# A hybrid trunk on eight cores: the queue order of the even mixer taken from a table of places

## What was changed

Every nominal time of the even mixer's stages is taken out of the stage functions, which now yield nothing. A new wrapper, `placed`, gives each step its time from a table, AT for tiles 1 to 16 (relative to STEP * i) and AT0 for the sample tile. Places within one stage never fall, so the steps of a generator stay in their order; what changes is how the stages of different tiles are interleaved on an engine. A step's work, its waits and its tiles are as before. Steps that load w_out move from the start generator of the GpSimd queue to the end of pool_c of tile 0, and the three start generators get a time ahead of all others. For equal times the order of the generator list decides, and that list is now alphabetical by stage. AT0 is shown in part, and of the some 90 edited yields a few stand for all.

```diff
@@ @@
 NT = 17
 STEP = 40.0
-SHIFT = 8.0
...
+def placed(name, i, steps):
+
+    for _, t in zip(steps, (AT if i > 0 else AT0).get(name, ())):
+        yield STEP * i + t
...
+AT = {
+    "act_a": (-9.12, 6.28, 8.10, 11.18, 14.67, 15.81, 18.97, 20.06),
+    "act_a2": (18.25, 21.78, 21.78, 26.65, 30.03, 31.22, 33.10, 39.03, 40.10, 40.30, 40.30),
+    "act_b": (62.63, 69.89, 73.50, 75.97, 75.97, 75.97, 76.00, 79.15, 79.78, 79.96, 80.03, 80.03, 81.77, 82.38, 86.12, 86.27, 86.49, 86.49,
+              86.64, 86.67),
+    "act_c": (90.55, 91.34, 98.18, 98.51, 99.08, 100.93),
+    "act_d": (107.26, 119.43),
+    "dve_a": (-1.56, 9.59, 10.61, 14.53, 15.80, 23.12),
+    "dve_a2": (21.86, 23.95, 26.95, 27.83, 27.90, 28.37, 29.22, 32.48),
+    "dve_b": (63.55, 64.00, 65.23, 66.53, 67.61, 67.61, 67.61, 68.17, 68.17, 69.40, 71.81, 76.43, 76.43, 76.43, 79.54, 80.19, 80.19, 80.19,
+              80.19, 85.60, 85.60, 85.85, 86.69, 86.69, 87.29),
+    "dve_c": (87.63, 90.22, 90.22, 90.22, 92.03, 95.13, 96.06, 99.59),
+    "dve_d": (99.66, 104.85, 107.98, 114.33, 114.46, 115.38, 117.14, 119.12),
+    "pe_a": (0.93, 5.32, 5.32, 5.32, 5.32, 5.45, 6.03, 6.03, 6.03, 6.03, 7.16, 7.86, 9.77, 10.42, 11.00, 11.21, 11.21, 11.21, 11.74, 13.79,
+             14.04, 15.57, 16.79, 16.79),
+    "pe_a2": (21.29, 21.76, 25.29, 28.04, 28.27, 29.35, 38.94, 39.28, 39.89),
+    "pe_b": (59.63, 63.79, 64.81, 64.81, 65.11, 66.21, 66.22, 66.22, 66.58),
+    "pe_c": (86.34, 86.66, 86.66, 90.70, 92.00, 92.96, 95.27, 95.34, 95.34, 96.56, 97.56, 97.56),
+    "pe_d": (113.00, 115.19, 117.53, 118.28, 118.28),
+    "pe_l": (68.62, 68.62, 70.95, 70.95, 72.07, 72.22, 76.51, 78.16, 78.48, 79.11, 79.11, 80.14, 82.13, 83.88, 84.80, 84.80, 84.80, 85.47),
+    "pool_a": (-9.81, -2.53, 4.55, 4.55, 6.88, 10.20),
+    "pool_a2": (11.12, 11.52, 17.93, 21.23, 21.48, 32.92, 32.95),
+    "pool_d": (96.58, 97.45, 98.12, 107.41),
+    "sp_d": (-8.56, 18.81),
+    "sp_e": (-167.83,),
+}
+AT0 = {
...
+    "pe_a": (-1112.47, -1112.47, -1112.47, -1108.94, -1020.05, -918.14, -918.14, -904.91, -904.91, -888.55, -877.93, -874.03, -832.56,
+             -816.98, -816.98, -782.72, -752.74, -734.95, -712.39, -709.26, -585.50, -582.12, -559.68, -478.89),
+    "pe_a2": (-444.38, -375.14, -211.63, -146.06, -108.91, -92.46, -92.46, -88.39, -79.93),
...
+    "sp_d": (-38.79, 26.42),
+    "sp_e": (-163.48, -152.62, -130.67, -121.43, -121.43, -71.01, -71.01, -71.01, -62.68, -59.99, -58.94, -38.92, -38.92, -38.92, -38.92,
+             -8.54),
+}
...
-def tile_time(i):
-    return STEP * i + (SHIFT if i > 0 else 0.0)
...
-B0 = 53.0
-LEV = 3.4
...
-C0 = 80.8
-CLEN = 7.5
-SC0 = 69.0
-SCX = 6.0
-SCJ = 2.7
-D0 = 96.0
...
...
@@ pe_d @@
     for h in range(2):
-        yield t0 + 8 + 0.4 * h
+        yield
         q.wait_ge("sg", i)
...
-    yield t0 + 11
+    yield
     q.wait_ge("y", i, 0)
     q.wait_ge("y", i, 1)
...
     for h in range(2):
-        yield t0 + 13 + 2 * h
+        yield
         q.wait_ge("yT", i)
...
@@ pool_d @@
-    yield t0 + 1.2
+    yield
     q.wait_ge("bon", i)
...
-    yield t0 + 2.7
+    yield
     q.wait_ge("bv", i)
...
-    yield t0 + 4.5
+    yield
     q.wait_ge("ov", i)
...
-    yield t0 + 6.2
+    yield
     q.wait_ge("og", i)
...
@@ pool_a2 @@
-    yield t0 + 20.0
+    yield
...
     q.then_inc(e.tensor_tensor(ar_r, K.jsl(xr, i), K.jsl(t3v[:, :, 1:g.W], i), ALU.mult), "rt", i)
-    yield t0 + 22.0
+    yield
...
@@ sp_e @@
     if i > 0:
-        yield tile_time(i) - 30
+        yield
         q.wait_ge("h", i - 1)
...
@@ tensor_program, and the other four in the same way @@
     for i in range(NT):
-        gens += [pe_c(q, K, i), pe_a(q, K, i), pe_a2(q, K, i), pe_b(q, K, i), pe_l(q, K, i), pe_d(q, K, i)]
+        for name, stage in (("pe_a", pe_a), ("pe_a2", pe_a2), ("pe_b", pe_b), ("pe_c", pe_c), ("pe_d", pe_d), ("pe_l", pe_l)):
+            gens.append(placed(name, i, stage(q, K, i)))
```

More of the change, by code:

```diff
@@ new lines @@
+AT0 = {
+    "act_a": (-339.58, -308.76, -290.93, -189.26, -171.22, -101.63, -37.64, -37.64),
+    "act_a2": (-41.33, -5.08, 18.45, 18.45, 18.45, 18.45, 30.68, 38.19, 38.19, 40.48, 41.01),
+    "act_b": (45.21, 65.43, 65.81, 70.01),
+    "act_c": (75.19, 77.12, 78.30),
+    "act_d": (107.42, 124.09),
+    "dve_a": (-468.19, -435.41, -418.63, -339.59, -244.11, -240.11),
+    "dve_a2": (-289.46, -249.68, -206.40, -166.66, -105.44, -50.36, -45.19, 3.88),
+    "dve_b": (41.47, 41.47, 41.47, 41.47, 52.12, 56.60, 56.60, 56.60, 57.37, 57.52),
+    "dve_c": (65.96, 69.84, 69.84, 70.72, 70.72, 72.79, 84.60, 84.60, 84.60, 84.60, 84.60, 84.60, 86.64, 89.02, 89.02, 91.24),
+    "dve_d": (85.64, 105.80, 113.81, 118.54, 118.54, 118.54, 121.27, 126.31),
+    "pe_a": (-1112.47, -1112.47, -1112.47, -1108.94, -1020.05, -918.14, -918.14, -904.91, -904.91, -888.55, -877.93, -874.03, -832.56,
+             -816.98, -816.98, -782.72, -752.74, -734.95, -712.39, -709.26, -585.50, -582.12, -559.68, -478.89),
+    "pe_a2": (-444.38, -375.14, -211.63, -146.06, -108.91, -92.46, -92.46, -88.39, -79.93),
+    "pe_b": (-49.59, 4.02, 45.65, 46.22, 46.89),
+    "pe_c": (66.06, 70.50, 70.50, 71.64, 72.17, 72.17, 74.48, 75.10, 76.36, 77.81, 82.24, 85.56, 87.87, 96.97, 97.96, 97.96),
+    "pe_d": (112.57, 116.47, 120.50, 121.48, 124.84),
+    "pe_l": (60.97, 60.97, 61.47, 61.47, 62.88, 63.42),
+    "pool_a": (-443.54, -351.28, -331.61, -282.66, -248.78, -227.74),
+    "pool_a2": (-281.82, -278.18, -268.95, -225.41, -196.93, -146.16, -141.39),
+    "pool_c": (4.65, 76.12, 77.01, 77.01, 77.01, 80.31, 82.84, 94.93),
+    "pool_d": (82.77, 100.94, 110.11, 117.16),
+    "sp_d": (-38.79, 26.42),
+    "sp_e": (-163.48, -152.62, -130.67, -121.43, -121.43, -71.01, -71.01, -71.01, -62.68, -59.99, -58.94, -38.92, -38.92, -38.92, -38.92,
+             -8.54),
+}
@@ L509, in act_a @@
     q.then_inc(ins, "ss", i)
-    yield t0 - 5.0
+    yield
     q.wait_ge("tr", i)
@@ L536, in act_a @@
         q.then_inc(ins, "pb", i, gi)
-    yield t0 + 13.5
+    yield
     q.wait_ge("ip", i, 5)
@@ L552, in act_a2 @@
 def act_a2(q, K, i):
-    t0, g, m, e, n = tile_time(i), GEO[i], K.m, q.e, GEO[i].n
+    g, m, e, n = GEO[i], K.m, q.e, GEO[i].n
     pbv, t3v = K.pbv(i), K.t3v(i)
-    yield t0 + 6.2
+    yield
     q.wait_ge("xs", i, 0)
@@ L565, in act_a2 @@
     for hj in range(2):
-        yield t0 + 14.2 + 1.5 * hj
+        yield
         q.wait_ge("zw", i, hj)
@@ L583, in act_a2 @@
         q.then_inc(ins, "ta", i, hj)
-    yield t0 + 18.0
+    yield
     q.wait_ge("kk", i)
@@ L589, in act_a2 @@
     q.then_inc(ins, "kk2", i)
-    yield t0 + 19.0
+    yield
     q.wait_ge("lp", i, 0)
@@ L598, in act_a2 @@
     q.then_inc(ins, "e1", i)
-    yield t0 + 19.8
+    yield
     q.wait_ge("e1", i)
@@ L620, in act_a2 @@
     q.then_inc(ins, "yA", i)
-    yield t0 + 31.5
+    yield
     q.wait_ge("bo", i)
@@ L627, in act_a2 @@
     for h in range(2):
-        yield t0 + 33.6 + 0.7 * h
+        yield
         q.wait_ge("vt", i, h)
@@ L636, in pool_a @@
 def pool_a(q, K, i):
-    t0, g, m, e, n = tile_time(i), GEO[i], K.m, q.e, GEO[i].n
+    g, m, e, n = GEO[i], K.m, q.e, GEO[i].n
     pbv = K.pbv(i)
-    yield t0 - 11
+    yield
     q.wait_ge("ss", i)
@@ L695, in pool_a2 @@
 def pool_a2(q, K, i):
-    t0, g, m, e, n = tile_time(i), GEO[i], K.m, q.e, GEO[i].n
+    g, m, e, n = GEO[i], K.m, q.e, GEO[i].n
     pbv, t3v = K.pbv(i), K.t3v(i)
-    yield t0 + 14.4
+    yield
     q.wait_ge("sgt", i)
     q.then_inc(e.tensor_scalar(m.sg[i % 3][:, 0:n], m.sg[i % 3][:, 0:n], 0.5, 0.5, ALU.mult, ALU.add), "sg", i)
-    yield t0 + 14.6
+    yield
     q.wait_ge("xs", i, 0)
@@ L773, in dve_a @@
 def dve_a(q, K, i):
-    t0, g, m, e, n = tile_time(i), GEO[i], K.m, q.e, GEO[i].n
+    g, m, e, n = GEO[i], K.m, q.e, GEO[i].n
     pbv = K.pbv(i)
-    yield t0 - 10
+    yield
     q.wait_ge("rs", i)
@@ L796, in dve_a2 @@
 def dve_a2(q, K, i):
-    t0, g, m, e, n = tile_time(i), GEO[i], K.m, q.e, GEO[i].n
+    g, m, e, n = GEO[i], K.m, q.e, GEO[i].n
     pbv = K.pbv(i)
     for hj in range(2):
-        yield t0 + 15.9 + 1.5 * hj
+        yield
         q.wait_ge("tw", i, hj)
@@ L842, in dve_a2 @@
     for hj in range(2):
-        yield t0 + 21.0 + 0.6 * hj
+        yield
         q.wait_ge("bc", i, hj)
@@ L888, in pe_b @@
         for h in range(2):
-            yield t0 + 1.5 * c + 0.6 * h
+            yield
             q.wait_ge("kt", i)
@@ L1016, in act_b @@
 def act_b(q, K, i):
-    t0, g, m, e = tile_time(i) + B0, GEO[i], K.m, q.e
+    g, m, e = GEO[i], K.m, q.e
     for c, s in g.chunks:
-        yield t0 + 0.8 + 1.5 * c
+        yield
         q.wait_ge("bt", i, s, 0)
@@ L1036, in dve_b @@
 def dve_b(q, K, i):
-    t0, g, m, e = tile_time(i) + B0, GEO[i], K.m, q.e
+    g, m, e = GEO[i], K.m, q.e
     for c, s in g.chunks:
-        yield t0 + 1.4 + 1.5 * c
+        yield
         q.wait_ge("bt", i, s, 1)
@@ L1115, in pe_c @@
         oa, orr = (64, 0) if s == 0 else (0, 64)
-        yield t0
+        yield
         q.wait_ge("V", i, 0)
```

(61 more changed lines are left out.)

121 lines of the change are left out of this document (49 added, 72 removed).

## The computation

```python
def trunk(x, start, st_pool, st_shift, st_wkv, st_conv, st_lru, prm):
    for layer in range(DEPTH):          # DEPTH = 2: an even layer, then an odd one
        i = layer // 2
        if layer % 2 == 0:
            h = rmsnorm(x, prm['ev_norm_g'][i])
            p = h @ prm['ev_w_in'][i]   # 1024 -> 2816
            yA, nb = pool_mixer(p[..., :POOL_DIM], st_pool[i], start, ...)
            yB, ns, nS = rwkv7_mixer(p[..., POOL_DIM:], st_shift[i], st_wkv[i], ...)
            y = jnp.concatenate([yA, yB], -1).astype(x.dtype)
            x = x + y @ prm['ev_w_out'][i]
        else:
            ...                         # gMLP spatial gating and RG-LRU
        hf = rmsnorm(x, prm['ff_norm_g'][layer])
        x = x + jnp.square(jax.nn.relu(hf @ prm['ff_w1'][layer])) @ prm['ff_w2'][layer]

# rwkv7_mixer: the recurrence over time, 12 heads with a 64 x 64 state each
def step(S, inp):
    r_t, k_t, v_t, w_t, kk_t, a_t = inp
    Sk = jnp.einsum('bhvk,bhk->bhv', S, kk_t)
    S = (S * w_t[:, :, None, :] - Sk[..., None] * (kk_t * a_t)[:, :, None, :]
         + v_t[..., None] * k_t[:, :, None, :])
    return S, jnp.einsum('bhvk,bhk->bhv', S, r_t)
```

## Baseline

| | before |
|---|---|
| time, median of 3 (range) | 3302.49 us (3288.63 to 3361.26) |
| the profiled execution's own time | 3297.82 us |
| its span on the slowest core | 3296.3 us (all cores 3255.8 to 3296.3) |
| PE / DVE / ACT / POOL busy, whole span | 82% / 32% / 27% / 32% |
| mean granted TensorE clock, that core | 0.816 |
| PE's share of the chain that ended last | 66% |
| PE busy from 400 to 1360 us (even mixer alone) | 828.70 of 960 us, clock 0.80 |

### Its profile

How to read it: one execution, slowest core, us unless ns; L and a number is a source line. 1 busy time by engine, 2 the same in 40 slices (tenths; PEclk the granted TensorE clock), 3 DMA queues, 4 the chain that set the end, 5 groups by cost and what they waited for, 6 DMA issues and landing times.

```text
span 3296.3 us, 78466 instructions; the slowest of 8 cores (3255.8 to 3296.3 us)
## 1 busy us (share of the span) xinstructions
PE 2693.8 (82%) x32433; PEld 1901.2 (58%) x32568; DVE 1060.1 (32%) x1715; ACT 890.5 (27%) x1787; POOL 1054.9 (32%) x1253
## 2 busy tenths in 40 slices
PE   2878888888888888898874998995368847998998
PEld 2757777788777777787762444442245523444443
DVE  1244445443445454444330101000156640111101
ACT  1212233222323332322112222220155623213220
POOL 2343334432333344433112242340023314223230
PEclk7677788877878887878776999998688978997888
DMA  9131000000000000001208202118922262211101
GB/s 127 47 86 25 22 22 22 6 17 21 22 22 22 22 22 2 22 21 42 52 15 177 76 30 84 39 36 187 72 84 78 97 138 67 68 39 58 39 26 45
DMA packets 68270, 172.63 MB, mean 52 GB/s; under 512 B 31504, under 2 KB 33040, under 8 KB 62288
## 3 DMA queue, kind: packets, MB, share of 16 engines
q1 hardware_dynamic: 61440, 119.89, 14.9%
q0 software_dynamic: 6480, 47.71, 8.0%
HBM read 176.64 MB, written 38.65 MB: 65 GB/s over the span
## 4 chain that ended last, share of the span: by engine, by line
PE 66%; DVE 10%; issue 7%; POOL 5%; DMA 5%; SPq 3%; ACT 2%; DVEq 0%; POOLq 0%; ACTq 0%
PE ps L1529 15%; PE ps L1516 15%; PE ps L983 7%; PE ps L428 6%; PE ps L1131 4%; PE ps L1165 2%; PE ps L1176 2%; PE ps L1376 2%; PE ps L1193 2%; DMA xn<-xm 1%; DMA o_conv_s<-ECs 1%; SPq L2215 1%; DVE G L1061 1%; PE ps L1144 1%; PE ps L1157 1%
## 5 line engine op out<-in xcount | busy, mean ns | idle before, releaser
L1529 PE MATMUL ps<-w,act 128*128 128x512 bf16 (+1 forms) x2132 | 508.3, 400 | 2.8
L1516 PE MATMUL ps<-hTm,w 128*128 128x512 bf16 (+1 forms) x2516 | 489.8, 356 | 10.4 <-ACT hTm L1589 3.1
L1641 POOL TENSOR_TENSOR act<-rt 128x512 bf16<-128x512 f32 (+1 forms) x320 | 287.0, 901 | 324.1 <-ACT rt L1563 322.8
L1516 PEld LDWEIGHTS ps<-hTm,w 128*128 128x128 bf16 x2560 | 226.3, 101 | 273.2 <-issue 94.1
L1529 PEld LDWEIGHTS ps<-w,act 128*128 128x128 bf16 (+1 forms) x2176 | 221.4, 103 | 275.7 <-issue 97.1
L1563 ACT ACTIVATE rt<-ps 128x512 f32<-128x512 f32 (+1 forms) x320 | 166.8, 522 | 447.7 <-PE ps L1516 421.5
L428 PE MATMUL ps<-hT,w_in 128*128 128x128 bf16 (+1 forms) x2992 | 248.4, 252 | 13.9 <-DMA w_in<-w_in_e 7.0
L428 PEld LDWEIGHTS ps<-hT,w_in 128*128 128x128 bf16 x2992 | 214.0, 116 | 33.6 <-issue 19.5
L1698 DVE SCALAR_TENSOR_TENSOR hm<-xn,sm,gff 128x1024 bf16<-128x1024 f32 (+1 forms) x34 | 43.6, 1282 | 505.8 <-POOL sm L1650 505.8
L666 POOL COPY pb<-pb 128x4 f32<-128x4 f32 x80 | 18.3, 229 | 586.4 <-ACT pb L535 586.4
L1648 POOL TENSOR_SCALAR sm<-sm 128x1 f32<-128x1 f32 (+1 forms) x85 | 18.7, 220 | 548.3 <-ACT junkm L1581 214.3
(11 more groups left out here) (269 smaller groups left out, 4995.3 us busy)
## 6 DMA issues: line engine op xcount, KB each, us to landing
w<-ff_w POOLq DMA_DIRECT2D x32, 1024.0 KB, 27.5
xn<-xm SPq DMA_DIRECT2D x32, 512.0 KB, 5.6
xr<-xm SPq DMA_DIRECT2D x32, 512.0 KB, 4.7
xm<-xd SPq DMA_DIRECT2D x33, 256.0 KB, 3.2
xa<-xe SPq DMA_DIRECT2D x16, 512.0 KB, 5.0
xd<-xe SPq DMA_DIRECT2D x16, 512.0 KB, 4.4
xm<-xr SPq DMA_DIRECT2D x16, 512.0 KB, 3.2
xno<-xm SPq DMA_DIRECT2D x16, 512.0 KB, 5.6
```

Of the source, the lines that this page charges most:

```text
L1516: ins = e.matmul(K.ps[bank][:, 0:n], m.W1[l][:, o:o + 128], hT[:, k * 512:k * 512 + n], start=k == 0, stop=k == 7)
L1529: ins = e.matmul(K.ps[banks[hh]][0:b.n, :], m.act[:, f * 512 + x * 128:f * 512 + x * 128 + b.n], m.W2[l][:, f * 1024 + hh * 512:f * 1024 + ...
L1641: q.then_inc(e.tensor_tensor(m.act[:, f * 512:f * 512 + b.cols], rt, rt, ALU.mult), "act", l, k3)
```

## On the chip

The edit saved 3.4% of the run time.

The kernel after is faster: the ratio of its time to that of the kernel before is 0.9656, with a 95% interval of 0.9573 to 0.9739. The four runs gave 3181.66 to 3432.42 us with a median of 3223.09; in two of them a die ran at a lower clock, and every ratio in this text leaves such runs out, here resting on 3181.66 and 3184.96 us of these four and on another of 3162.78 us. At 0.9656 the gain is 113 us of some 3290 us (3290 * 0.0344).

The account below looks back on a forecast made before the run. TensorE was taken to bound the even mixer, leaving only idle time and clock to win. Waits at 3.6 and clock at 1.5 us a tile made about 5, or 80 us over 16 tiles: 3222 us, 3120 to 3305 in 8 of 10.

Parts of the forecast that it names:

- TensorE sets the pace, and only its idle time and its clock can be won: Even mixer, 400 to 1360 us: TensorE busy 828.70 of 960 us; winnable are 131.3 us idle and the 0.80 clock's cost.
- Half of three waits goes, 3.6 us a tile: TensorE's waits for yb, G and XU, 72.9 of 131.3 idle us: half goes, 36 us in 960.
- A better clock, 1.5 us a tile: TensorE in the mixer: fewer gaps mean a somewhat better clock, estimated at 1.5 us a tile.
- Nothing at the sample tile: Sample tile at the start: it waits mostly for transfers, so no gain was counted there.
- The table's places named as the reason: Second Gram pair moved, GpSimd root ahead of AR products, yb transposes one level later: these pull apart some waits; unsized separately.
- The sum: Waits and clock together: 5 us a tile, 80 us over 16 tiles.
- The rival, that waits are only moved: Steps pulled ahead stall another queue: 3.8 us a tile added, nothing won, 3363 us; slower by over 2% had chance 0.10.

## Review

### Why the prediction was right on the time, and which of its steps missed

Main cause: the table puts the steps of all queues so that they agree, and TensorE loses about a third of its idle time and some of the time in which it is busy at a low clock. From tile 2 to tile 14 (twelve tiles of the even mixer, mean of the eight cores) the kernel takes 1030.6 us in place of 1119.1: 47.7 us less idle and 40.8 us less busy time of TensorE for the same matmuls. Of the two pieces that were put back alone, the one that counts is TensorE's stage d, the gate product, the transposes of yb (the gated output of the group norm) and the output projection: with these five places back at the nominal ones of before, the twelve tiles took 1086.0 us, and the wait for yb on the slowest core rose from 10.1 to 35.3 us. And the table works only together: with it in the queues of VectorE and GpSimd alone the kernel was slower at 1.0162, in those of TensorE and ScalarE alone slower at 1.0145, with all queues on it for the prompt tiles faster at 0.9751, with the sample tile too at 0.9656.

The prediction's points, one by one:

- **TensorE sets the pace, and only its idle time and its clock can be won.** Right for the mixer's steady tiles, where TensorE is busy for 965.2 of 1119.1 us before and 924.4 of 1030.6 after. At the place of the longest wait the chain of work that ended last went through GpSimd and VectorE before and lies on TensorE after.
- **Half of three waits goes, 3.6 us a tile.** The waits were those of TensorE for yb, for the masked Gram matrices G and for XU, the key norm's factor. The size of the term was right, with 47.7 / 12 = 4.0 us measured. The step under it was wrong. The three waits fell from 85.8 to 12.4 us on core 7, by 86% and not by half, and others grew by about 45 us: for the level copies in slotB, for T, a scratch tile that ScalarE writes, and stops of the level products for which the profile names no releaser. Half of three waits, and nearly all of three waits less new ones, give about the same sum by chance.
- **A better clock, 1.5 us a tile.** Less than half of what came: the same matmuls took 40.8 / 12 = 3.4 us a tile less. The prediction took it from one gap, behind which a product took 0.42 us in place of 0.27. Gaps alone do not give the size. With stage d put back, 22.8 us more idle time came with 32.6 us more busy time. But with only TensorE and ScalarE on the table 29.4 us more idle time than before came with 2.0 us more busy time, and with only VectorE and GpSimd on it 0.4 us with 21.3 us.
- **Nothing at the sample tile.** Wrong by 18.6 us: the first output step starts at 279.1 us in place of 297.7. With the sample tile's nominal places put back it starts at 299.1 us again, and the ratio goes from 0.9656 to 0.9751.
- **The table's places named as the reason.** The prediction named three, and the runs bear out one in part: the transposes of yb, one level step further down TensorE's queue, belong to the five places that cost 55.4 us when put back, and were not moved alone. The second Gram pair's new place is worth nothing that the runs can tell: with TensorE's stage b at nominal places the ratio was 0.9668 (0.9648 to 0.9688). The earlier root on GpSimd does not shorten the wait for yb by itself: with the queues of VectorE and GpSimd on the table and TensorE's old, this wait was 47.3 us on the slowest core, not less than before.
- **The sum.** 80 us were predicted and 113 measured on the slowest core. The predicted 3222 us meets the median of all four runs, 3223.09 us, by luck, as the three runs behind the ratio took 3162.78 to 3184.96 us. As a mean of the cores the gain is 122 us: 89.4 in the 16 prompt tiles, 18.6 at the sample tile, and 14.0 behind the mixer. The 5 us a tile were 7.4 us in the twelve tiles from 2 to 14, and the other four of the 16 gave only 1 us more together, so that 80 us come close to 89.4 partly by luck. The 14.0 us behind the mixer are within the spread of that part: in seven kernels with the same code there it took 1515.0 to 1538.4 us.
- **The rival, that waits are only moved.** It did not hold for the whole table, but it is what happens to each half of it. The two vector queues on the table brought a new wait of 32.9 us in twelve tiles, behind the copies of BKtm, the transposes that stage b makes. TensorE and ScalarE on it had 99.1 us in waits behind XU, BKtm, xd and slotA, where the kernel before had 30.4.

Left open: what stops the level products where the profile names no releaser (36.1 us in twelve tiles after, the largest row left, two of which, looked at one by one, fall inside a level step where the code has no wait); why the clock falls in a stretch without a gap; which of stage d's five places carries the 55.4 us, and which places carry the rest, as only stages b and d of TensorE were put back; and which step of the sample tile wins its 18.6 us.

### What to carry to other kernels

When several engines run static queues, the order of one queue is good or bad only against the others. Here each half of a set that wins together lost alone, and it lost even where it removed the very wait that it was meant for. Read the largest wait of the limiting engine, and ask whether that engine could do another ready step there, and whether that step's own input comes in time; here the move of stage d in TensorE's queue was worth 55.4 us with the other queues on the table, and an earlier group norm with TensorE's old order nothing. Do not price a gap of TensorE by a fixed factor for the clock behind it: the busy time that came with more idle time ran from 2.0 us for 29.4 to 32.6 us for 22.8. Compare stretches of equal work, from one milestone to the same one, and not of equal time, and split the difference into idle and busy time.

### What was not expected of the hardware

TensorE's clock fell while it had no gap: from 746 to 770 us on core 7 of the kernel after the profile shows it busy throughout, and the granted clock goes from 1.00 to 0.50. And its busy time for equal work moved with the order of the queues, with or without idle time: 965.2 us in twelve tiles before, 924.4 after, and 986.5 with only VectorE and GpSimd on the table, where the idle time is that of before (154.3 against 153.9 us).
